# Folded filter taps, a latents-first norm, and modulation as row sums on VectorE in a two-layer diffusion backbone

**Trace summary.** One profiled execution on the slowest core, in us unless ns is written; L12 is line 12 of the kernel. 1 busy time (PEld: TensorE's weight loads), 2 busy tenths in 40 slices (PEclk: granted clock), 3 DMA queues, 4 the chain that ended last, 5 costly groups with the idle time before them and its releaser, 6 DMA issues.

```text
span 1896.2 us, 42913 instructions
## 1 busy us (share of the span) xinstructions
PE 1831.8 (97%) x19890; PEld 1354.1 (71%) x19890; DVE 641.5 (34%) x880; ACT 460.4 (24%) x596; POOL 44.0 (2%) x54
## 2 busy tenths in 40 slices
PE   8999999998999999999998899999999999999997
PEld 3677776786788887776877887677667776665665
DVE  3547655445332322227745552011111111101012
ACT  4322244323343432114324441000000000000001
POOL 0000000002000001100000010000000000000000
PEclk9999999999999999999999997999999999999999
DMA  8631211244132227722332388999999999999991
GB/s 358 278 133 50 104 57 45 89 162 150 67 109 91 88 90 291 305 102 77 134 114 78 133 322 340 360 413 370 375 366 409 387 393 375 369 393 383 403 380 48
DMA packets 65330, 435.65 MB, mean 230 GB/s; under 512 B 7298, under 2 KB 8450, under 8 KB 21635
## 3 DMA queue, kind: packets, MB, share of 16 engines
q1 hardware_dynamic: 60994, 405.08, 55.4%
q0 software_dynamic: 4160, 27.90, 3.7%
HBM read 431.90 MB, written 1.05 MB: 228 GB/s over the span
## 4 chain that ended last, share of the span: by engine, by line
PE 86%; DVE 6%; DMA 3%; ACT 2%; issue 2%; SPq 0%; POOL 0%; DVEq 0%; ACTq 0%
PE psum L1895 24%; PE psum L1414 12%; PE psum L1915 12%; PE psum L1416 12%; PE psum L1415 12%; PE psum L1461 2%; DMA mod_units_e<-in_w_mod 1%; DVE squares L975 1%; PE psum L1532 1%; DVE units_lo L922 1%; DVE h_lo L968 1%; PE psum L1653 1%; PE psum L1871 1%; PE psum L1675 1%; ACT units_hi L570 1%
## 5 line engine op out<-in xcount | busy, mean ns | idle before, releaser
L1895 PE MATMUL psum<-expert_units,gathered 128*32 128x256 f32 (+1 forms) x9216 | 468.9, 363 | 1.9 <-issue 1.9
L1895 PEld LDWEIGHTS psum<-expert_units,gathered 128*32 128x32 f32 x9216 | 317.4, 110 | 147.2 <-issue 7.2
L1414 PE MATMUL psum<-h_hi,units_hi 128*128 128x512 f32 (+1 forms) x928 | 344.5, 371 | 12.8 <-DVE h_lo L968 5.9
L1416 PE MATMUL psum<-h_hi,units_lo 128*128 128x512 f32 (+1 forms) x928 | 335.1, 361 | 0.0
L1415 PE MATMUL psum<-h_lo,units_hi 128*128 128x512 f32 (+1 forms) x928 | 334.7, 361 | 0.0
L922 DVE TENSOR_TENSOR units_lo<-raw_units,units_hi 128x2048 fp32r<-128x2048 f32 (+2 forms) x88 | 175.1, 1991 | 316.2 <-ACT units_hi L570 316.1
L570 ACT ACTIVATE units_hi<-raw_units 128x2048 fp32r<-128x2048 f32 (+2 forms) x88 | 147.3, 1674 | 417.1 <-PE psum L1416 353.9
L1915 PE MATMUL psum<-expert_units,expert_midT 128*32 128x256 f32 x4080 | 228.3, 379 | 0.5 <-issue 0.3
L1414 PEld LDWEIGHTS psum<-h_hi,units_hi 128*128 128x128 f32 x928 | 175.4, 189 | 57.1 <-issue 23.3
L1915 PEld LDWEIGHTS psum<-expert_units,expert_midT 128*32 128x32 f32 x4080 | 139.9, 110 | 81.4 <-issue 2.9
L1416 PEld LDWEIGHTS psum<-h_hi,units_lo 128*128 128x128 f32 x928 | 175.4, 189 | 27.3
(11 more groups left out here) (269 smaller groups left out, 1865.9 us busy)
## 6 DMA issues: line engine op xcount, KB each, us to landing
expert_units<-in_moe_up SPq DMA_DIRECT2D x128, 1024.0 KB, 9.3
expert_units<-in_moe_w SPq DMA_DIRECT2D x88, 1024.0 KB, 7.4
expert_units<-in_moe_up_rest SPq DMA_DIRECT2D x64, 768.0 KB, 6.2
raw_units<-in_w_in SPq DMA_DIRECT2D x40, 1024.0 KB, 4.9
raw_units<-in_ffn_w SPq DMA_DIRECT2D x22, 1024.0 KB, 4.9
mod_units<-in_w_mod POOLq DMA_DIRECT2D x20, 1024.0 KB, 10.6
raw_units<-in_ffn_w SPq DMA_DIRECT2D x16, 704.0 KB, 5.3
raw_units<-in_w_pab SPq DMA_DIRECT2D x16, 512.0 KB, 3.5
```

The lines of the kernel that those rows point to most:

```text
L1414: MM(o, wh, xh, start=first, stop=False)
L1416: return MM(o, wl, xh, start=False, stop=last)
L1895: ins = MM(o[GRP * q:GRP * (q + 1), :], G[:, k, at, GRP * rr:GRP * (rr + 1)], W[:, kk, q, :], start=k == 0 and rr % 2 == 0, stop=k == DK - ...
```

**Timings so far.**

- median of 3 runs: 1894.33 us (1892.52 to 1894.75)
- the profiled execution's own time, and its span: 1898.03 us, 1896.2 us
- TensorE matmuls, busy: 1831.8 us, 97%
- VectorE, busy: 641.5 us, 34%
- ScalarE, busy: 460.4 us, 24%
- GpSimd, busy: 44.0 us, 2%
- chain that ended last: TensorE 86%, VectorE 6%, DMA 3%, ScalarE 2%, issue 2%
- 740 to 860 us: busy TensorE, VectorE, ScalarE; DMA: 119.2, 32.2, 21.4 us; 209 GB/s
- loads of layer 1's modulation units, 20 of 1024 KB: 10.6 us from issue to landing, median

**Reference program.**

```python
def implicit_filters(L, w1, b1, w2, b2, w3, freq):
    ...
    a = jnp.sin(freq[0].astype(f32) * (z @ w1.astype(f32) + b1.astype(f32)))
    a = jnp.sin(freq[1].astype(f32) * (a @ w2.astype(f32) + b2.astype(f32)))
    h = a @ w3.astype(f32)
    dist = jnp.abs(pos - L // 2) * (2.0 / L)
    ...
    h = h * (jnp.exp(-dist[:, None] * rates[None, :]) + HY_DECAY_SHIFT)

def reference(...):
    s_lat = jax.nn.silu(c)[:, None, :]
    s_ctx = jax.nn.silu(c_ctx)[None, None, :]
    xl, xc = x, ctx
    for l in range(DEPTH):
        last = l == DEPTH - 1
        mod_l = jnp.split(s_lat @ w_mod[l] + b_mod[l], N_MOD, axis=-1)
        mod_c = jnp.split(s_ctx @ w_mod[l] + b_mod[l], N_MOD, axis=-1)
        hc = modulate(rmsnorm(xc, norm1_g[l]), mod_c[0], mod_c[1])
        if last:
            k_c, v_c = jnp.split(hc @ w_in[l, :, ATT_W:3 * ATT_W], 2, axis=-1)
        else:
            ...
        hl = modulate(rmsnorm(xl, norm1_g[l]), mod_l[0], mod_l[1])
        q_l, k_l, v_l, u_l, ga_l, gb_l = split_proj(hl @ w_in[l])
        o_att = neighbourhood_attention(heads(q_l), heads(k_l), heads(v_l), heads(k_c), heads(v_c), rpb[l])
        o_hy = hyena(u_l, *hy_l)
        xl = xl + mod_l[2] * merge(o_att, o_hy, ga_l, gb_l, w_pa[l], w_pb[l], w_o[l])
        hl = modulate(rmsnorm(xl, norm2_g[l]), mod_l[3], mod_l[4])
        xl = xl + mod_l[5] * channel_mixer(hl, l, ...)
```

**Change tried.** Three parts. First, the filter network's second activation is folded about the middle tap (sum and difference of taps at equal distance), so that each spectrum group is made from 128 folded taps instead of 256, with bins shifted by a half; ten groups per layer become eight. The one tap without a partner goes apart: eight one-column matmuls per layer and, in each convolution, four ScalarE scalings and one VectorE addition. Second, layer 1's first norm makes the eight latent items ahead of the first unit and the eight context items two at a time behind units 1 to 4. Third, layer 1's modulation, but for the last trip, is no longer multiplied on TensorE: the weight is loaded with outputs on the partitions, 20 loads of 1 MB in three places, and VectorE multiplies each row by the conditioning vector and sums it, 56 operations of 1024 elements (shift 1 and scale 1 for both streams, the rest for the latents alone). The last filter weights and decays have the ring's fourth place.

```diff
+MROWS, MROW_RING, BOTH_ROWS = 20, 3, 8
+MROW_STEPS = [(v, h, s) for v in range(MROWS) for h in range(2) for s in range(v >= BOTH_ROWS, 2)]
+MROW_LOADS = (0, 5, 7, 9, 12, 16)
...
+        def norm_items(q):
+            if q == 2:
+                return [(k, s) for s in (1, 0) for k in range(DK)]
+            return [(k, s) for k in range(DK) for s in range(1 if q == 3 else 0, 2)]
...
@@ gpsimd
-                    mod1_loads(0)
-                    for k in range(1, MTRIPS - 1):
-                        mod1_loads(k)
-                        if k > 1:
-                            square_add(2, k - 1)
+                    for k, v in enumerate(MROW_LOADS):
+                        if k:
+                            square_add(2, k)
+                        mod_row_loads(v, (*MROW_LOADS, MROWS)[k + 1])
...
@@ scalar
-                for q in range(early, 10):
+                for q in range(early, 8):
                     spectrum_out(l, q)
                     norm_hi(2 * l, SHIFT1, HH, 2 * (q - early), 2)
...
+                        for ch in range(4):
+                            last = A(lone_part[:, ch, :], UV[:, ch, s * L + P:(s + 1) * L], ACT.Identity, scale=lone[:, 4 * o + ch:4 * o + ch + 1])
@@ vector
+            def acts_folded():
+                dve.wait_ge(f_ac, 4)
+                after, before = act2[:, P:L], act2[:, 1:P + 1][:, ::-1]
+                TT(act1[:, 0:P], after, before, ALU.add)
+                TT(act1[:, P:L], after, before, ALU.subtract)
+                V_.tensor_copy(act1[:, L:L + 1], act2[:, 0:1]).then_inc(f_po, 1)
...
+            def mod_row_steps(first, end):
+                for v, h, s in MROW_STEPS[first:end]:
+                    if h == 0 and s == (v >= BOTH_ROWS):
+                        dve.wait_ge(m1_in[v % MROW_RING], 16 * (v // MROW_RING + 1))
+                        if 0 < v < BOTH_ROWS:
+                            dve.wait_ge(md_use, v)
+                    w = mring[:, v % MROW_RING, h * D:(h + 1) * D]
+                    to = w if s else PS[:, 2 + 2 * h:4 + 2 * h, :].rearrange("p b f -> p (b f)")
+                    col = MCH + 2 * v + h
+                    ins = STT(to, w, 1.0, srows[:, s, :], ALU.mult, ALU.mult, accum_out=mod[:, col, s:s + 1])
+                    if h and s:
+                        ins.then_inc(md_use, 1)
...
-                norm_lo(2 * l, SHIFT1, na1, HH, HL)
+                norm_lo(2 * l, SHIFT1, na1, HH, HL, end=DK if l else None)
...
+                    if l and 1 <= n <= 4:
+                        norm_lo(2, SHIFT1, na1, HH, HL, DK + 2 * n - 2, DK + 2 * n)
...
                     for m in range(DK):
-                        if 1 <= m < MTRIPS:
-                            mod_row(1, m - 1)
                         lo(b["down"] + 2 * m + 2, 0, 11 * P if m < DK - 1 else 2048)
-                        if 1 <= m < MTRIPS:
-                            mod_out(1, m - 1)
+                        mod_row_steps(8 * m, 8 * m + 3)
                         if m == DK - 1:
+                            rows_biased(GATE1, GATE2, 1, MROWS)
                             decayed(1)
...
                         lo(b["down"] + 2 * m + 3, 1, 11 * P if m < DK - 1 else 2048)
+                        mod_row_steps(8 * m + 3, 8 * m + 8)
...
@@ tensor
-            def filter_spectra(l, first=0, end=10):
+            def filter_spectra(l, first=0, end=8):
...
-                            if s == 0 and 1 <= m < MTRIPS:
-                                mod_turn(1, m - 1)
-                        if m < MTRIPS - 1:
-                            mod_units(1, m)
```

More of the change, by code:

```diff
@@ L126, in build @@
         cb = part_of("hy_conv_b", "p (l m) -> p l m", l=2)
+        lone_decay = part_of("lone_decay")
         router = part_of("moe_router", "p (k e) -> p k e", k=DK)
@@ L139, in build @@
         sq = sb(top, "squares", [P, 2, TOK])
-        act1 = sb(top, "filter_act", [P, L])
+        act1 = sb(top, "filter_act", [P, L + 1])
+        lone = sb(top, "lone_taps", [P, 8])
         PS = top.enter_context(nc.psum_tensor("psum", [P, 8, 512], F32))
@@ L160, in place @@
                 return sb(here, name, shape, dt)
-        spec = place("filter_spectra", 0, [BINS, 2, 5, HY_W])
+        spec = place("filter_spectra", 0, [BINS, 2, 4, HY_W])
+        lone_part = place("lone_part", 16, [P, 4, P])
         dftf = place("dft_forward", 20, [P, 3 * BINS])
@@ L269, in build @@
         m_in = [sem(f"m_in{n_}") for n_ in range(MRING)]
-        m1_in = [sem(f"m1_in{n_}") for n_ in range(MRING)]
+        m1_in = [sem(f"m1_in{n_}") for n_ in range(MROW_RING)]
+        rows_in, rows_ready, md_use, md_rows = (sem("mod_" + s) for s in ("rows_in", "rows_ready", "rows_use", "rows_out"))
         m2_in = [sem(f"m2_in{n_}") for n_ in range(MRING)]
@@ L371, in last_square, with trip @@
             return sq[:, k % 2, k // 2 % 2 * L:(k // 2 % 2 + 1) * L]
+        def trip(l, i):
+            return MTRIPS if l else i
         def mod_rows_out(l, i):
@@ L525, in square_add, with mod_row_loads @@
                 nc.gpsimd.tensor_tensor(square_sum(q), one, sq[:, k % 2, c0:TOK], ALU.add).then_inc(n_add, 1)
[L527 to L530, removed]
+            def mod_row_loads(first, end):
+                for v in range(first, end):
+                    if v >= MROW_RING:
+                        pool.wait_ge(md_use, v - MROW_RING + 1)
+                    load(mring[:, v % MROW_RING, :], t["w_mod_rows"][v], m1_in[v % MROW_RING])
             for l in range(2):
                 if l == 1:
-                    load(decays[1][:], t["decay"], tap_in[1])
+                    load(srows[:], t["cond_rows"], rows_in)
                     load(dftks[1][:], t["dftk"], tap_in[1])
                     pool.wait_ge(unit_done, base[0]["down"])
-                    mod1_loads(0)
-                    for k in range(1, MTRIPS - 1):
-                        mod1_loads(k)
-                        if k > 1:
-                            square_add(2, k - 1)
[L542 to L546, removed]
+                    for k, v in enumerate(MROW_LOADS):
+                        if k:
+                            square_add(2, k)
+                        mod_row_loads(v, (*MROW_LOADS, MROWS)[k + 1])
+                        if k == 0:
+                            load(decays[1], t["decay"], tap_in[1])
+                            load(fw3s[1], t["hy_w3"], tap_in[1])
+                            for o in range(2):
+                                load(fb_rows[1][o], t["hy_bias"][1][:, o], tap_in[1])
                 pool.wait_ge(unit_done, base[l]["u"] + 1 - l)
@@ L610, in norm_hi @@
                 mb = MCH * (q // 2) + shift * DK
-                streams = range(1 if q == 3 else 0, 2)
-                todo = [(k, s) for k in range(DK) for s in streams]
+                todo = norm_items(q)
                 for j in range(first, min(first + count, len(todo))):
@@ L621, in spectrum_out @@
             def spectrum_out(l, q):
[L622 to L623 removed]
+                act.wait_ge(f_pe, 9 * l + 4 + q)
+                A(spec[:, q // 4, q % 4, :], PS[:, spectrum_bank(l, q), :], ACT.Copy).then_inc(f_ac, 1)
             def filter_arg(j):
@@ L706, in _ @@
                         A(swapped[HALF:BINS, :], PS[0:HALF, 4, :], ACT.Copy).then_inc(y_sw, 1)
+                        act.wait_ge(y_fold, n + 1)
+                        if n:
+                            act.wait_ge(y_z, n)
+                        for ch in range(4):
+                            last = A(lone_part[:, ch, :], UV[:, ch, s * L + P:(s + 1) * L], ACT.Identity, scale=lone[:, 4 * o + ch:4 * o + ch + 1])
+                        last.then_inc(y_lone, 1)
                         units = QK_AT[l][n - 4 * l]
@@ L794, in _ @@
                     act.nop().then_inc(up_silu, 1)
+                    act.wait_ge(rows_in, 16)
+                    A(srows[:], srows[:], ACT.Silu).then_inc(rows_ready, 1)
                     with act.Fori(0, NB) as i:
@@ L945, in mod_out, with rows_biased @@
                    ALU.add).then_inc(md_out, 1)
+            def mod_row_steps(first, end):
[10 more added lines that the diff above has]
+                        ins.then_inc(md_use, 1)
+            def rows_biased(first, end, s0, units):
+                dve.wait_ge(md_use, units)
+                m = slice(MCH + first * DK, MCH + end * DK)
+                TT(mod[:, m, s0:2], mod[:, m, s0:2], bmod[:, m].unsqueeze(2).to_broadcast([P, (end - first) * DK, 2 - s0]),
+                   ALU.add).then_inc(md_rows, 1)
             def mod_both(l, i):
@@ L954, in norm_reciprocal, with norm_lo @@
                 link(V_.reciprocal(rs[:, c0:TOK], rs[:, c0:TOK]))
-            def norm_lo(q, shift, scale, hh, hl):
+            def norm_lo(q, shift, scale, hh, hl, first=0, end=None):
                 mb = MCH * (q // 2) + shift * DK
-                streams = range(1 if q == 3 else 0, 2)
-                todo = [(k, s) for k in range(DK) for s in streams]
-                first = items_before[q]
```

(91 more changed lines are left out.)

62 lines of the change are left out of this document (33 added, 29 removed).

**After the run.** Change in run time: -1.2%.

The changed kernel takes 1870.84 us (median of 4 runs, 1868.27 to 1874.43) against 1894.33 us before. The ratio is 0.988, with a 95% interval of 0.9868 to 0.9892: 23.5 us less, where 26 us were forecast. The profiled executions, 1871.31 us (span 1869.5 us) and 1898.03 us (span 1896.2 us), lie 26.7 us apart.

What follows compares the result with a forecast made beforehand. TensorE, 97% busy, was taken to set the pace wherever the change acts. The terms summed as 1894.3 - 16 (modulation) - 7 (layer 1's spectra and norm) - 4 (layer 0's start) + 1 (additions) = 1868 us, 1855 to 1883 us 8 times in 10.

Steps and rivals of the forecast that it cites:

- the other two: Folding the filter taps and the new order of layer 1's norm, some 10 us of gain together.
- The modulation: Layer 0's down projection: layer 1's modulation leaves TensorE, a block shrinks from 19.4 to about 15.3 us; net gain 16 us.
- late loads of the rows: Last three blocks of layer 0's down projection: four 1 MB rows per block through three places, 10.6 us each; 5 us charged.
- VectorE would just fit: Layer 0's down projection: eight row sums, two units_lo and the residual additions fill 14 of a block's 15.3 us on VectorE.
- Layer 1's spectra and norm: Before layer 1's first unit: fewer spectra matmuls, latent items first, norm's last item about 10 us sooner; net gain 7 us.
- the give-back: Layer 1's units: context items of the norm, put between the following units, give back some 3 us.
- The saving itself: Layer 1's filter spectra: 12 of 32 full-width matmul records stay and half-width ones halve, 11 us less.
- Layer 0's start: The same spectra saving in layer 0, where loads bind part of it and 16 norm items stay: 4 us gained.
- The additions in the convolutions: The two additions per convolution cost about 1 us.
- The way to the other side: VectorE runs after TensorE, from 3 us waits for 12 late rows and 1.6 us sums: near 1905 us; slower, chance 0.05.

**Why the prediction was right, and where its terms were not.**

The forecast was 1868 us, and 1870.84 us was measured. The direction and the main mechanism were right; that the total came within 3 us was luck, since the terms missed by more than that and the misses cancelled. The main cause of the gain is that layer 1's modulation left TensorE, which bounds layer 0's down projection: 19.6 us of matmuls and 1.9 us of transposes went, and the stretch between the first and the last addition to the residual fell from 133.0 to 112.1 us, by 20.9 of the 23.5 us. With the modulation put back on TensorE alone, and everything else of the change kept, the kernel took 1893.58 us beside 1892.92 us of the kernel before (ratio 1.0008, interval 0.9995 to 1.0022). So without this part the other two, forecast as 10 us together, gave nothing that can be told from zero.

**The modulation, forecast as 16 us net.** The forecast removed 21.5 us of TensorE work and charged 5 us for late loads of the rows. The first part held, the charge was the error. A row load took 6.7 us from issue to landing (median), and not the 10.6 us of the old loads, which went out four at a time; VectorE waited 3.0 us for them in all, and none of it reached TensorE, whose only wait from 727 to 843 us was 0.5 us for ScalarE. The profile's rows of these loads, first of the kernel before, then of the changed one (KB each, median us from issue to landing):

```profile
mod_units<-in_w_mod POOLq DMA_DIRECT2D x20, 1024.0 KB, 10.6
```

```profile
mod_units<-in_w_mod_rows POOLq DMA_DIRECT2D x20, 1024.0 KB, 6.7
```

When the sums were cut to an eighth of their length, VectorE's work in the stretch fell from 102 to 54 us and the stretch stayed at 112.1 us. That VectorE would just fit, 14 of 15.3 us per block, was right: it was busy for 102 of 116 us.

**Layer 1's spectra and norm, forecast as 7 us net.** The forecast let the norm's last item come 10 us sooner and gave 3 us back to the context items behind the units. The item came 11.0 us sooner, measured from the last addition, but 8.3 us went back, and 2.7 us were left at the end of layer 1's convolutions. The mis-sized term is the give-back. In fact each of the four units with two context items behind it took 7.29 instead of 6.15 us, since a unit's chain runs through ScalarE and VectorE (TensorE waited 1.30 us for VectorE in such a unit, 0.56 us in one without), and then the transposes ahead of the first convolution waited 3.40 us for the last item. With the old norm order alone restored, the kernel took 1866.99 us (ratio to the kernel before 0.9866, interval 0.9851 to 0.9881, against 0.9868 to 0.9892), and from the last addition to the last product of the convolutions 98.3 us instead of 99.1 us. So the new order gave no gain, and what the profiles show gained in this stretch, against 101.8 us before, is from folding. The saving itself was mis-sized too. The forecast was 11 us less TensorE work. The half-width matmuls of the spectra were these before:

```profile
L1528 PE MATMUL psum<-decay,dft_filter 128*64 128x512 f32 x16 | 3.9, 605 | 0.0
```

Full-width ones fell by 8.8 us (14.7 to 5.9 us), half-width ones by 1.7 us (3.9 to 2.2 us), and the tap without a partner, which the forecast left out, added 1.8 us: 8.7 us less.

**Layer 0's start, forecast as 4 us.** The first norm item came 3.7 us sooner (42.94 against 46.65 us), and 3.7 to 4.9 us sooner in all seven profiles with folded taps. This term held.

**The additions in the convolutions, forecast as 1 us.** Each of layer 0's four convolutions has one such addition. Of 3.7 us only 0.9 us were left at layer 0's down projection, so 2.8 us went, not 1. By the last product of layer 0's convolutions 1.4 us had gone: there the extra addition, 0.69 us, stands in a chain with no other TensorE work behind it, and TensorE waited 1.89 us for the copy after it, against 1.17 us before. Right behind that longer wait TensorE's granted clock was at its lower level. The busy times at the same matmuls (window, its length, then TensorE matmuls, weight loads, VectorE, ScalarE, GpSimd, granted clock, DMA share and GB/s) show it, first of the kernel before, then of the changed one, then of a kernel with the folded taps alone, which has the same addition (the decays of its second filter order were read from the wrong place):

```profile
212.00:216.00 4.00, 3.82 (x17) 3.18 (x18) 2.32 (x2) 0.00 (x0) 0.62 (x2) 1.00 0.81 261
```

```profile
210.00:214.00 4.00, 4.00 (x11) 3.14 (x12) 1.98 (x1) 0.00 (x0) 0.28 (x1) 0.57 0.92 287
```

```profile
208.80:212.80 4.00, 4.00 (x18) 3.29 (x19) 1.99 (x1) 0.00 (x0) 0.29 (x1) 1.00 0.86 302
```

Eleven matmuls started in 4 us where before 17 did; this took the next 1.5 us of the lead. All seven profiles with the addition have the longer wait, of 1.87 to 1.90 us. Six of them have the lower clock behind it, 0.57 to 0.62 over 4 us, and the one shown last has not. From the last product of layer 0's convolutions to the first addition in the down projection that one took 520.5 us, the changed kernel 522.1 us and the kernel before 520.7 us. So the longer wait comes with the addition each time, and the fall of the clock often, but not always; that the wait causes it is not shown.

With the folded taps alone the kernel took 1891.09 us beside 1892.92 us (ratio 0.9998, interval 0.9983 to 1.0012): folding is worth some 2 us in the whole by the medians, and some 3 us at most by this interval, as layer 0 gives back part of its head start.

**The sum.** The errors cancelled by luck: 5 us too little for the modulation, 4.3 us too much for layer 1, 1.8 us too little loss in the convolutions. To the end of layer 1's convolutions the profiles give 24.4 us. By the experts' first matmul it is 27.2 us, of which they give back 0.5 us. The growth lies behind the output projection: from its first matmul to the experts' first one the changed kernel took 44.9 us and the kernel before 47.4 us. The changed kernel with each row sum cut to 128 elements, the same program there, also took 47.4 us, at a granted clock of 0.72 from 1100 to 1130 us against 0.89 in the changed kernel. So these 2.5 us are no effect of the change.

**The way to the other side** needed rows that make VectorE wait 3 us for each of twelve and sums of 1.6 us. (Its own sum, 36 + 22 - 43 us, gives 1909 us and not 1905 us.) The waits were 3.0 us in all. A sum took 1.22 us and the next began 1.15 us after it. This could have been seen ahead in the 1.21 us of a 1024-element operation before.

**What to carry to other kernels.**

Where one engine is busy without a break, look for work of another kind in its stream that the others can do in their slack, and count the slack by the period of that stretch: VectorE could take 73 us of row sums for 21 us of TensorE's time because it filled 102 of 116 us and no more. An item moved out of a wait is only gained if the place it moves to has slack on the engine that does it; eight items moved behind units whose chain runs through VectorE and ScalarE came back as 1.1 us per unit and a wait of 3.4 us. Judge such a move at the next point where the streams meet, not at the first matmul that starts sooner.

**What the runs showed of the hardware.**

A row sum with two float32 operands from SBUF and a running sum took 1.22 us for 1024 elements, no more than the plain product of two operands of that length took in the kernel before (1.21 us). The Trainium skill's "Vector Engine (DVE) Microarchitecture Reference", section "Points that are easy to get wrong", says that such an instruction with two SBUF sources that aren't bf16 runs at half the throughput. The trace differs: the row sums, but for those told next, ran at the rate of that product, and the measurement decides.

Five row sums took 2.3 us, one in each block in which GpSimd added squares. The timelines of VectorE and GpSimd in the changed kernel, one such case:

```profile
743.63 1.63 DVE L960 TENSOR_TENSOR units_lo<-raw_units,units_hi 128x1408 fp32r<-128x1408 f32 x1 [0.60 <-ACT units_hi L591]
745.18 2.31 DVE L995 SCALAR_TENSOR_TENSOR mod_units<-mod_units,condition_rows 128x1024 f32<-128x1024 f32 x1
...
747.61 1.23 DVE L995 SCALAR_TENSOR_TENSOR psum<-mod_units,condition_rows 128x1024 f32<-128x1024 f32 x1
```

```profile
744.20 2.21 POOL L546 TENSOR_TENSOR raw_units<-squares 128x512 f32<-128x512 f32 x1 [5.13 <-ACT squares L619]
```

The kernel before did that same addition with VectorE idle:

```profile
753.40 1.31 POOL L525 TENSOR_TENSOR raw_units<-squares 128x512 f32<-128x512 f32 x1
```

Against 1.31 us alone, GpSimd's addition took 0.90 us more when it began inside the `units_lo` of VectorE, which had 1.06 us to go (744.20 to 745.26 us). In the kernel before, the one such addition that began inside a `units_lo` (at 827.45 us) also took 2.20 us. The row sum that VectorE began at 745.18 us ended 1.08 us after GpSimd's end (746.41 us). Each seems to have stood still until the other's instruction was over. The Trainium skill's "SBUF — State Buffer", section "SBUF: two separate sides", states this: a VectorE instruction with two SBUF inputs and a GpSimd one lock the shared pair of ports for a whole instruction, and the later one blocks. By that rule, the trace agrees; it costs VectorE 1.1 us per case, 5 us in all, which its slack took up here.
